# Starting a projection with the contraction outermost, beside the modulation rows, and moving the remaining rows to a later phase

## The edit

The first 16 query and key tiles (2048 columns) are computed with the contraction outermost: chunk k of x is multiplied into all 16 output tiles, which are held in the eight banks of PSUM, two in each. Chunk k needs only rows k and 16 + k of the modulation, so rows, chunk of x, and a weight tile cut along the contraction come together. The weight array is laid out for it. The remaining 8 query and key tiles go as before, with one row each. That leaves 50 rows for the gate phase, which gets two more places for them in room that gate_b takes only later, and runs 5 to 7 rows in each attention step. In the expert turns a load of gates is issued between the rows instead of behind them. Of the diff, its core:

```diff
+WIDE_QK = 16
+ROWS_AHEAD = 2
+GATE_ROWS = (7, 7, 5, 7, 6, 6, 6, 6)
+ROW_SLOT = [r % 2 for r in range(14)] + [j % 4 for j in range(26)] + [(3, 0, 1)[j % 3] for j in range(12)] + \
+    [j % 2 for j in range(12)]
...
-        ada0 = [room(16 + 8 * j, D) for j in range(8)]
+        ada0 = [room(16 + 8 * j, D) for j in range(4)]
+        row_room = [ada[:, 0, :], ada[:, 1, :], room(68, D), room(76, D)]
...
+            def rows(k):
+                for j in range(2):
+                    r = 2 * k + j
+                    if r >= 4:
+                        sp.wait_ge(a0_used, r - 3)
+                    sp.dma_start(ada0[r % 4], A["ada"][16 * j + k]).then_inc(a0_slot[r % 4], 16)
+            rows(0)
+            sp.dma_start(hT[:], A["x"]).then_inc(x_in, 16)
+            sp.dma_start(cst("ones"), A["const"][:, CONST["ones"][0]:]).then_inc(const_in, 16)
+            sp.dma_start(vec[:], A["vec"]).then_inc(const_in, 16)
+            rows(1)
+            for k in range(KC):
+                load(k, A["w_in"][k], None if k < RING else k + 1 - RING)
+                if k + 2 < KC:
+                    rows(k + 2)
...
-            pool_e.wait_ge(a0_used, 24)
-            with pool_e.Fori(0, 32) as i:
-                for u in range(2):
-                    ada_load(i * 2 + u, u, A["ada"][i * 2 + (32 + u)])
+            pool_e.wait_ge(a0_used, 32)
+            for r in range(64):
+                if row_free(r) is not None:
+                    pool_e.wait_ge(a_free, row_free(r))
+                elif ROW_SLOT[r] >= 2:
+                    pool_e.wait_ge(acc_full, OUTS["gate"])
+                pool_e.dma_start(row_room[ROW_SLOT[r]], A["ada"][32 + r]).then_inc(a_slot[ROW_SLOT[r]], 16)
...
+            def x_chunk(k):
+                act.wait_ge(a0_used, 2 * k + 2)
+                ch.tick(act_fn(coef[:, k:k + 1], mod1[:, 16 + k:17 + k], ACT.Identity, scale=vc("norm1_g")[:, k:k + 1],
+                               bias=coef_f[:, k:k + 1]))
+                ch.link(act_fn(mod1[:, k:k + 1], mod1[:, k:k + 1], ACT.Identity, bias=vc("ada_b")[:, k:k + 1]))
+                act.wait_ge(scaled_x, k // 4 + 1)
+                ch.link(act_fn(X[:, k, :], X[:, k, :], ACT.Identity, scale=coef[:, k:k + 1], bias=mod1[:, k:k + 1]))
+                act_fn(XH1[:, k, :], X[:, k, :], ACT.Copy).then_inc(x1_high, 1)
+            for k in range(KC):
+                x_chunk(k)
+                tile_in("qk", 0, 0, k)
+                high(W1, "qk", 0, 0, k, k % RING, fresh=(k < 2))
+            def bank_out(b):
+                act.wait_ge(acc_full, WIDE_QK)
+                act_fn(qk[:, 2 * b:2 * b + 2, :], ps[:, b, :].rearrange("p (a c) -> p a c", a=2), ACT.Copy)\
+                    .then_inc(acc_free, 2)
+            tile_in("qk", 0, 0, 16)
+            high(W1, "qk", 0, 0, 16, 0)
+            for b in range(4):
+                bank_out(b)
+            tile_in("qk", 0, 0, 17)
+            high(W1, "qk", 0, 0, 17, 1)
+            for b in range(4, 8):
+                bank_out(b)
...
-            pe.wait_ge(xl_ready, 4)
-            with pe.Fori(0, 24 // U) as i:
-                for u in range(U):
-                    pe.wait_ge(acc_free, i * U + (u + 1))
-                    split_tile("qk", i, U, u, ps[:, u % BANKS, 0:T], W1, lambda k: XH1[:, k, :],
-                               lambda k: XL1[:, k, :])
+            for k in range(KC):
+                pe.wait_ge(x1_ready, k + 1)
+                for j in range(PIECES):
+                    pe.wait_ge(lo_ready, 16 + SPLIT["qk"] + PIECES * k + j + 1)
+                    for t in range(PB):
+                        u = PB * j + t
+                        to, cols = ps[:, u // 2, (u % 2) * T:(u % 2 + 1) * T], slice(t * P, (t + 1) * P)
+                        w_high = W1[:, (PIECES * k + j) % DEEP, cols]
+                        w_low = ring_low[:, k % RING, u * P:(u + 1) * P]
+                        mm(to, w_high, XH1[:, k, :], start=(k == 0 and u % 2 == 0), stop=False, skip_group_check=True)
+                        mm(to, w_high, XL1[:, k, :], start=False, stop=False, skip_group_check=True)
+                        ins = mm(to, w_low, XH1[:, k, :], start=False, stop=(k == KC - 1), skip_group_check=True)
+                    ins.then_inc(piece_used if j < PIECES - 1 else acc_full, 1)
...
+            scale_x(0)
+            for k in range(KC):
+                dve.wait_ge(x1_high, k + 1)
+                vv.tensor_tensor(XL1[:, k, :], X[:, k, :], XH1[:, k, :].bitcast(F32), ALU.subtract)\
+                    .then_inc(x1_ready, 1)
+                low(W1, SPLIT["qk"] + PIECES * k + 1, k, k % RING)
+                if k % 4 == 2 and k < 14:
+                    scale_x(k // 4 + 1)
+                if k + ROWS_AHEAD < KC:
+                    rows(k + ROWS_AHEAD)
...
-                if at < 96:
+                for _ in range(2):
                     ada_static(at, mod1[:, at:at + 1])
                     at += 1
...
-                for _ in range(3):
-                    if at < 96:
-                        ada_static(at, mod1[:, at:at + 1])
-                        at += 1
+                for _ in range(GATE_ROWS[u] - 2):
+                    ada_static(at, mod1[:, at:at + 1])
+                    at += 1
```

More of the change, by code:

```diff
@@ L55, with row_free, rows_of_slot @@
 DEEP = 2 * PIECES
+WIDE_QK = 16
[3 more added lines that the diff above has]
+    [j % 2 for j in range(12)]
+ROW_TURN = [ROW_SLOT[:r].count(ROW_SLOT[r]) for r in range(64)]
+TWO_SLOTS = ROW_SLOT.count(0)
+def row_free(r):
+    earlier = [q for q in range(r) if ROW_SLOT[q] == ROW_SLOT[r]]
+    return TWO + earlier[-1] + 1 if earlier else None
+def rows_of_slot(s):
+    return max(r for r in range(64) if ROW_SLOT[r] == s) + 1
 PB = 4
@@ L347, in build_program @@
         acc_free = sem("acc_free")
-        a_slot = [sem(f"a_slot{j}") for j in range(2)]
+        a_slot = [sem(f"a_slot{j}") for j in range(4)]
         a_free = sem("a_free")
@@ L357, in build_program @@
         c_silu = sem("c_silu")
-        a0_slot = [sem(f"a0_slot{j}") for j in range(8)]
+        a0_slot = [sem(f"a0_slot{j}") for j in range(4)]
+        gain_ready = sem("gain_ready")
+        scaled_x = sem("scaled_x")
+        x1_high = sem("x1_high")
+        x1_ready = sem("x1_ready")
         a0_used = sem("a0_used")
@@ L440, in _ @@
             sp.dma_start(cb[:, 0, :], A["c"]).then_inc(c_in, 16)
[L441 to L451, removed]
+            def rows(k):
[13 more added lines that the diff above has]
+                    rows(k + 2)
             sp.dma_start(const[:, 0:CONST["ones"][0]], A["const"][:, 0:CONST["ones"][0]]).then_inc(tables_in, 16)
             sp.dma_start(mixw, A["pool_mix"]).then_inc(tables_in, 16)
-            with sp.Fori(0, 72 // RING - 1) as i:
+            with sp.Fori(0, (72 - WIDE_QK) // RING) as i:
                 for u in range(RING):
-                    load(u, A["w_in"][i * RING + (RING + u)], i * RING + (u + 1))
+                    load(u, A["w_in"][i * RING + (WIDE_QK + u)], i * RING + (WIDE_QK + u + 1 - RING))
             for t in range(8):
@@ L540, in _, with turn_loads @@
             pool_e.dma_start(cb[:, 1, :], A["c_ctx_2"]).then_inc(c2_in, 16)
-            with pool_e.Fori(0, TURNS) as i:
-                pool_e.wait_ge(at_ready, i * 16 + (16 + TWO))
-                pool_e.dma_start(G, gates_dram[i + 1]).then_inc(g_in, 16)
+            pool_e.dma_start(G, gates_dram[1]).then_inc(g_in, 16)
+            def turn_loads(i, last=False):
                 for u in range(12):
                     ada_load(i * 12 + (76 + u), u % 2, A["ada"][i * 12 + (108 + u)])
+                    if u == 7 and not last:
+                        pool_e.wait_ge(at_ready, i * 16 + (32 + TWO))
+                        pool_e.dma_start(G, gates_dram[i + 2]).then_inc(g_in, 16)
+            with pool_e.Fori(0, TURNS - 1) as i:
+                turn_loads(i)
+            turn_loads(TURNS - 1, last=True)
             pool_e.wait_ge(acc_full, OUTS["peer"] + 32 * (TURNS - 1) + 16)
@@ L622, in _ @@
             act.wait_ge(x_in, 16)
[L623 to L633, removed]
-                for u in range(U):
-                    tile_in("qk", i, U, u + 2)
-                    high(W1, "qk", i, U, u + 2, (u + 2) % RING)
-                    qk_out(i, u)
+            for b in range(4):
+                act_fn(X[:, 4 * b:4 * b + 4, :], hT[:, 4 * b:4 * b + 4, :], ACT.Square).then_inc(squared, 1)
@@ new lines, in _ @@
+            act.wait_ge(var_ready, 1)
+            act_fn(rs[:, 0:T], rs[:, 0:T], ACT.Sqrt).then_inc(std_ready, 1)
+            act.wait_ge(gain_ready, 1)
+            def x_chunk(k):
[6 more added lines that the diff above has]
+                act_fn(XH1[:, k, :], X[:, k, :], ACT.Copy).then_inc(x1_high, 1)
@@ L639, in v_out @@
+            tile_in("qk", 0, 0, 17)
+            high(W1, "qk", 0, 0, 17, 1)
+            for b in range(4, 8):
+                bank_out(b)
+            for u in range(WIDE_QK, 24):
+                tile_in("qk", 0, 0, u + 2)
```

(72 more changed lines are left out.)

## The computation

```python
mod = jax.nn.silu(c) @ ada_w[layer] + ada_b[layer]          # 2048 x (6 * 2048)
shift1, scale1, gate1, shift2, scale2, gate2 = jnp.split(mod[:, None, :], 6, axis=-1)
xn = rms_norm(h, norm1_g[layer]) * (1.0 + scale1) + shift1
proj = xn @ w_in[layer]                                      # q, k, v, pool, gate_a, gate_b
...
h = h + gate1 * (merged @ w_out[layer])
xn2 = rms_norm(h, norm2_g[layer]) * (1.0 + scale2) + shift2
...
```

## Where the time went without the edit

| what | before |
|---|---|
| median of 3 runs | 3718.78 us (3716.57 to 3723.57) |
| the profiled execution | 3716.17 us, its span 3714.4 us |
| TensorE (PE) busy | 3511.8 us, 95% |
| VectorE (DVE) busy | 2525.5 us, 68% |
| ScalarE (ACT) busy | 1727.7 us, 47% |
| DMA, mean over the span | 223 GB/s |
| share of PE in the chain that ended last | 87% (DMA 5%, DVE 4%) |

### One profiled run, no edit

How to read it: one execution, slowest core, us unless ns; L and a number is a source line. 1 busy time by engine, 2 the same in 40 slices (tenths; PEclk the granted TensorE clock), 3 DMA queues, 4 the chain that set the end, 5 groups by cost and what they waited for, 6 DMA issues and landing times.

```text
span 3714.4 us, 71782 instructions
## 1 busy us (share of the span) xinstructions
PE 3511.8 (95%) x27438; PEld 3364.1 (91%) x27438; DVE 2525.5 (68%) x4250; ACT 1727.7 (47%) x3141; POOL 116.1 (3%) x209
## 2 busy tenths in 40 slices
PE   0799999989999999999999999999998999999998
PEld 0799888988999999999999999898966899999998
DVE  7886432888757787878787878653356576677554
ACT  0542221453955454545454545552145565555444
POOL 0000000000200000000000000000000000000000
PEclk8899999999999999999999999999999999999999
DMA  9886775654566777686867677542220455555554
GB/s 411 340 340 250 281 280 224 248 192 146 206 260 216 290 264 292 244 306 232 313 240 299 252 296 261 196 149 95 78 77 12 171 175 194 194 194 194 173 193 156
DMA packets 118193, 829.42 MB, mean 223 GB/s; under 512 B 13104, under 2 KB 13232, under 8 KB 26800
## 3 DMA queue, kind: packets, MB, share of 16 engines
q1 hardware_dynamic: 88416, 619.20, 45.7%
q0 software_dynamic: 29520, 206.58, 14.6%
HBM read 806.86 MB, written 16.78 MB: 222 GB/s over the span
## 4 chain that ended last, share of the span: by engine, by line
PE 87%; DMA 5%; DVE 4%; ACT 2%; issue 1%; POOL 0%; SPq 0%; DVEq 0%; ACTq 0%
PE ps L1072 23%; PE ps L1074 23%; PE ps L1073 23%; PE ps L1047 9%; DMA arena<-in_ada 2%; PE ps L1134 1%; PE ps L1136 1%; PE ps L1137 1%; DMA ring<-in_peer_down 1%; ACT arena L557 1%; PE ps L1105 1%; DMA gates_scratch<-arena 1%; DMA gates_scratch<-cb 1%; PE ps L1434 1%; PE ps L1061 0%
## 5 line engine op out<-in xcount | busy, mean ns | idle before, releaser
L557 ACT ACTIVATE w_parts<-ring 128x512 fp32r<-128x512 f32 x1288 | 797.3, 631 | 967.3 <-PE ps L1074 740.1
L1074 PE MATMUL ps<-x_high,ring_low 128*128 128x256 f32 (+1 forms) x4192 | 1185.1, 283 | 0.0
L1581 DVE TENSOR_TENSOR ring_low<-ring,w_parts 128x512 fp32r<-128x512 f32 x1288 | 835.4, 688 | 420.0 <-ACT w_parts L557 399.4
L1072 PE MATMUL ps<-x_high,w_parts 128*128 128x256 f32 (+1 forms) x2784 | 797.3, 286 | 82.5 <-DVE ring_low L1581 64.1
L1074 PEld LDWEIGHTS ps<-x_high,ring_low 128*128 128x128 f32 x4192 | 793.9, 189 | 7.7
L1073 PE MATMUL ps<-x_low,w_parts 128*128 128x256 f32 (+1 forms) x2784 | 794.9, 286 | 0.0
L1072 PEld LDWEIGHTS ps<-x_high,w_parts 128*128 128x128 f32 x2784 | 528.8, 190 | 92.1 <-DVE ring_low L1581 64.5
L1073 PEld LDWEIGHTS ps<-x_low,w_parts 128*128 128x128 f32 x2784 | 528.8, 190 | 8.2
L1581 DVE TENSOR_TENSOR ring_low<-ring,w_parts_ff 128x512 fp32r<-128x512 f32 (+1 forms) x544 | 357.1, 674 | 209.2 <-ACT w_parts_ff L557 202.1
L1072 PE MATMUL ps<-at_high,w_parts 128*128 128x256 f32 x1792 | 497.2, 277 | 0.0
L1074 PE MATMUL ps<-at_high,ring_low 128*128 128x256 f32 x1792 | 494.8, 276 | 0.0
(11 more groups left out here) (250 smaller groups left out, 5799.4 us busy)
## 6 DMA issues: line engine op xcount, KB each, us to landing
ada<-in_ada POOLq DMA_DIRECT2D x160, 1024.0 KB, 7.0
ring<-in_peer_down SPq DMA_DIRECT2D x128, 1024.0 KB, 4.9
ring<-in_peer_up SPq DMA_DIRECT2D x128, 1024.0 KB, 5.2
ring<-in_w_in SPq DMA_DIRECT2D x102, 1024.0 KB, 5.9
ring<-in_w_up SPq DMA_DIRECT2D x88, 1024.0 KB, 4.8
ring<-in_w_down SPq DMA_DIRECT2D x64, 704.0 KB, 4.1
arena<-in_ada SPq DMA_DIRECT2D x32, 1024.0 KB, 19.4
ring<-in_w_out SPq DMA_DIRECT2D x16, 1024.0 KB, 5.0
```

The costliest lines, as they stand in the source:

```text
L557: return nc.scalar.activation(*a, **k)
L1072: mm(to, w_high, high(k), start=(k == 0), stop=False)
L1074: ins = mm(to, w_low, high(k), start=False, stop=(k == k_all - 1))
L1581: vv.tensor_tensor(ring_low[:, slot, cols], ring[:, slot, cols], parts[:, m, 0:w].bitcast(F32), ALU.subtract).then_inc(lo_ready, 1)
```

## Timing with the edit

Faster: a run takes 1.7% less time than it did.

The kernel with the change took 3655.21 us (median of 4 runs, 3652.29 to 3657.58) beside 3717.68 us for the kernel before (median of 4, 3712.78 to 3723.57): 62.5 us less, ratio 0.9833, 95% interval 0.9819 to 0.9848.

A forecast was written before the change was run, and what follows sets the result against it. The prediction took DMA to bound the opening before, and VectorE and DMA the new loop at 8 us a chunk. Gains of 48 us less 2 for banks and 5 for stalls made 41 us: 3678 us, range 3660 to 3706.

The forecast's parts named there:

- Three terms of the sum: Whole kernel: opening gains 48 us less 2 for emptying banks, gate phase loses 5, moved gate loads change nothing; sum 41 us.
- The start: Opening: products start after about four rows, first matmul near 33 us (an estimate) instead of 116.13 us.
- The pace of the loop: Sixteen-chunk loop of the opening: VectorE and DMA each need about 8 us a chunk, against TensorE's 5.4.
- The end of the opening: First sixteen query and key tiles: end near 155 us instead of 203, 48 us earlier.
- the 2 us taken off for the banks: Before tile 17: emptying eight PSUM banks gives back 1 to 2 us, entered as 2 in the sum.
- Five us of stalls in the gate phase: Gate phase: 50 rows where it had 34, about 375 GB/s needed, taken to cost 5 us of stalls.
- The gate loads change nothing, since TensorE hardly waits there: Expert turns: moving the gate loads was put at no change in time.
- The way to slower: Opening loop: TensorE at lower clock, 10.2 us a chunk, 6 us won; late rows stall eight attention steps 2.5 us each; 3733 us; slower 0.05.

## Review

### Why the prediction came out too small

**The cause.** The kernel gained 62.5 us (3717.68 to 3655.21), mainly because TensorE starts the first projection at 32.59 us and not at 116.13, and runs it while the 32 modulation rows arrive. With the rows all ahead of the first product, and everything else of the change kept, the kernel took 3695.1 us: the overlap alone is worth 40 us. In that kernel the first product starts at 101.10 us against 116.13, and tile 17 at 190.5 against 204.8, so some 14 us come from the rest of the new opening. By the traces, 10.3 us of the earlier start are a shorter way from the last row to the first product (four chunks of x scaled and one split there, not all sixteen), and 4.75 us come from loading two later rows behind the 32 and no longer among them; neither part was tested by itself. And 5 us (2 to 9 by the interval) come from loading the gates of the next expert turn earlier: the kernel before with that part alone took 3710.8 us against 3715.9.

**What failed.** The mechanism was right: an early start, then a loop at the pace of VectorE and DMA. Three terms of the sum were wrong in size, all in the same direction. The opening was forecast to gain 48 - 2 = 46 us and gained 56.5; the gate phase was to lose 5 us and lost none; the moved gate loads and the other late stages were put at nothing, and between the two profiled executions 7.6 us were gained there. So 41 became 64.1 us between these two, and 62.5 in the medians.

**The start: right.** "Near 33 us" was an estimate without a working, so how far it was luck stays open; it was 32.59. That DMA was the limit up to 116 us before holds only up to the last row, whose product began at 97.18 us; the 19 us behind it were VectorE's and ScalarE's.

**The pace of the loop: the limits right, the time a chunk too long.** The prediction said 8 us a chunk, by VectorE (two rows of 2.29 us, four subtractions of 0.69, 0.7 for x) and by DMA (3.15 MB at 393 GB/s). VectorE took 7.45 us, and the fourteen chunks with rows took 103.8 us, not 112. One error is in adding the durations of single instructions: in a run without waits each starts about 0.07 us before the recorded end of the one ahead, so four subtractions take 2.41 us and a row 2.21. The other is in the DMA rate: 393 GB/s is the mean of the whole opening before, with its slow first microseconds and the last ones, in which DMA had little to do; between 4 and 110 us it moved 422. In the loop it moved 414, which makes 7.6 us. Both limits were named, and both were there: multiplying only half of each row left the loop at 115.2 us, loading only half of each row left it at 115.7, where it had been, and both together brought it to 91.2 (and the kernel to 3627.3 us). VectorE's row of the trace alone would have misled: it had no gap while the rows ran, and yet less work for VectorE gained nothing. DMA's share of 1.01 in the same stage was the hint at the second limit. The Trainium skill's page "DMA: Bandwidth & Descriptors" (section Where 436 GB/s comes from) says that between HBM and SBUF the HBM side binds at about 358 GB/s, a figure it gets by dividing the 716 GB/s of a stack between two cores; by it a chunk would have needed an estimated 8.8 us. On the one core of this kernel the trace shows no such limit: 414 GB/s over 115.7 us, and 420 with half of each row multiplied.

**The end of the opening: 6.7 us too late, and compared with a point 1.8 us too early.** I had the sixteen tiles end near 155 us with 203 before. Tile 17 started at 148.29 us. Before, by the start of the value tiles (249.67 us less the 44.83 us from tile 17 to there), it was 204.8: the first matmuls there ran at half pace. Emptying the eight banks left TensorE idle for 0.75 us, not 1 to 2. Together with the 2 us taken off for the banks these make the 10.5 us between 46 and 56.5.

**Five us of stalls in the gate phase: wrong.** There were none: 0.56 us of idle time before, 0.56 us after, with 50 rows in place of 34 and DMA at 327 GB/s. I had reckoned with 375 GB/s in the attention steps, nearly the 393 of the opening; the trace has 349 there (268 to 515 us) and TensorE waited for nothing. What keeps the stalls away is at least in part the two more places: with two alone the kernel took 3667.3 us, and VectorE waited 110.5 us for rows where it waits 21.3 with four.

**"The gate loads change nothing, since TensorE hardly waits there": wrong.** The waits are short, about 2 us at each turn's start, but there are several, and they cost twice. Before, the 2 MB load was issued 24 us ahead of the end of a turn (1470.78 of 1494.49 us) and took 14.2 us to land; ScalarE then waited 4.9 us for one weight tile and 5.2 for two more, VectorE followed, and TensorE waited 2.06 us. Behind this wait, and behind four of the five turn starts in all, the clock fell from 2.4 to 1.2 GHz (granted clock 0.50 from 1495.5 to 1498.2 us here) for some 16 matmuls, 0.22 us apart where it is otherwise 0.12: 1.7 us more. With the load issued 67 us ahead of the end, the expert turns took 1344.5 us, not 1349.4. The remaining 2 to 3 us between the two profiled executions were not followed up, and single executions spread by 5 to 11 us.

**The way to slower: did not occur.** It had TensorE at its lower clock through the loop, idle a third of it. TensorE was idle for 19 of 115.7 us, in gaps of at most 2.6 us, and the granted clock was 0.95. It fell now and then (the matmul at 55.23 us, behind a gap of 2.6 us, lasted 0.55 us and the next ones 0.41 against 0.28), and came back. That the clock follows how busy TensorE has been is what the Trainium skill's page "TensorE: Matmul & The Clock Gate" (section Part 1: The HAM clock gate) states, and the trace agrees.

### What to carry to other kernels

Where a product waits for a vector of scales that arrives row by row, put the contraction outermost and let the products run beside the rows: the work stays, and part of the wait (here 40 us) is filled with it. A rate read as a limit should come from a stretch in which that engine is never idle: the mean of the opening was 393 GB/s where DMA under load moved 422. Before making one engine faster in such a loop, halve each suspected limit by itself and then both: two limits of one size hide each other, and here only the pair (115.7 to 91.2 us) shows what lies below. And a large load that isn't needed soon belongs where its queue has slack; here 2 MB issued in the last 24 us of a turn delayed three weight tiles, and cost more than TensorE's wait, since its clock fell behind most of these waits.

### What the runs showed of the hardware that was not expected

- DMA held 414 GB/s for 115.7 us on this one core while TensorE, VectorE and ScalarE worked (420 when half of each row was multiplied), hardly less than the 422 between 4 and 110 us of the kernel before, where TensorE was busy for only 9 us.
- VectorE instructions without a wait between them follow each other more closely than their recorded durations say: a multiply-and-sum of 2.28 us every 2.21 us, four subtractions of 0.69 us in 2.41.
- A short wait can cost a second time in TensorE's clock, and not always. At the start of an expert turn, about 16 matmuls ran at 0.22 us each behind four of five waits before (1.94 to 2.14 us, and not behind the longest, 2.25), and behind two of five after (1.84 and 1.81 us, and not behind the longest, 2.06). None of the 18 such waits of 1.50 to 1.63 us in the eight profiles shows it.
